# Twenty up-projection tile pairs of the last chunk by seven products of 256 tokens instead of eight

## The edit

For tiles 2 to 21 of the last chunk a pair is taken as a product of 2x2 blocks: two weight tiles (gate, value) by two halves of the inner dimension (four 128-row tiles each), by two halves of the tokens (256 each). Strassen's scheme in Winograd's form gets the four results from seven block products instead of eight, each of 4 x 3 matmuls of 256 columns. Three of the seven use weights as they are, four use sums of weight blocks. These sums are made by GpSimd after its work on the first chunk, kept in DRAM (`up_sums`), loaded in the last chunk into four buffers, and split there by GpSimd into rounded part and remainder. The combinations of the token halves are made by VectorE at the start of the last feed-forward part, rounded by ScalarE, and VectorE makes their remainders. Partial results that two outputs need are copied out of PSUM by ScalarE and added by VectorE. The value half of a pair loads only half of its weight block.

```diff
...
+LAST = CHUNKS - 1
+UNITS = range(2, NF)
+GROUPS = (range(2, FB[1] + 1), range(FB[1] + 1, FB[2] + 1), range(FB[2] + 1, NF))
+H = T // 2
+KH = KD_ // 2
+QUADS = 4
+SUM_STEPS = len(UNITS) * KH
...
+            def load_sum(t, i):
+                m = QUADS * (t - UNITS[0]) + i
+                if m >= QUADS:
+                    sp.wait_ge(m_done, m - QUADS + 1)
+                sp.dma_start(m_stage[m % QUADS][:, :, :].rearrange("p k n -> p (k n)"),
+                             up_sums[t - UNITS[0], SUM_PLACE[i]]).then_inc(m_loaded[m % QUADS], 16)
...
+                if (c, b) in VAL_OF:
+                    load_right_half(n)
+                    load_sum(VAL_OF[c, b], 2)
+                    load_sum(VAL_OF[c, b], 3)
+                else:
+                    load_block(n)
+                if (c, b) in GATE_OF:
...
+                    load_sum(GATE_OF[c, b], 0)
+                    load_sum(GATE_OF[c, b], 1)
...
+            left_low, right_low, left_high, right_high = (up_quad[:, i] for i in range(4))
+            for step in range(SUM_STEPS):
+                pool.wait_ge(quad_loaded, 16 * (step + 1))
+                nc.gpsimd.tensor_tensor(right_high, left_high, right_high, ALU.add).then_inc(quad_step, 1)
+                pool.wait_ge(quad_step, 3 * step + 1)
+                nc.gpsimd.tensor_tensor(left_high, left_low, left_high, ALU.subtract).then_inc(quad_step, 1)
+                pool.wait_ge(quad_step, 3 * step + 2)
+                nc.gpsimd.tensor_tensor(left_low, right_high, left_low, ALU.subtract).then_inc(quad_step, 1)
+                pool.wait_ge(quad_step, 3 * step + 3)
+                nc.gpsimd.tensor_tensor(right_low, right_low, left_low, ALU.subtract).then_inc(quad_summed, 1)
+            for m in range(QUADS * len(UNITS)):
+                at = m % QUADS
+                pool.wait_ge(m_loaded[at], 16 * (m // QUADS + 1))
+                nc.gpsimd.tensor_copy(m_hi[at][:, :, :], m_stage[at][:, :, :]).then_inc(m_rounded, 1)
+                pool.wait_ge(m_rounded, m + 1)
+                for k in range(0, KH, 2):
+                    last = nc.gpsimd.tensor_tensor(m_lo[at][:, k:k + 2], m_stage[at][:, k:k + 2],
+                                                   m_hi[at][:, k:k + 2].bitcast(F32), ALU.subtract)
+                last.then_inc(m_ready, 1)
...
+            def t_round(k):
+                act.wait_ge(t_made, k + 1)
+                copy(t_hi[:, k], t_tmp[:, k % 2], ACT.Copy).then_inc(t_rounded, 1)
+            def keep_first(t):
+                unit = t - UNITS[0]
+                act.wait_ge(p1_done, unit + 1)
+                if unit >= 2:
+                    act.wait_ge(gate_added, unit - 1)
+                copy(first_sums[:, t % 2, 0:H], ps[:, up_bank(t)[1], 0:H], ACT.Copy).then_inc(first_kept, 1)
+            def keep_crossing(t):
+                unit = t - UNITS[0]
+                act.wait_ge(m_done, QUADS * unit + 1)
+                if unit >= 2:
+                    act.wait_ge(crossed, unit - 1)
+                copy(crossing[:, t % 2], ps[:, up_bank(t)[0], H:], ACT.Copy).then_inc(crossing_kept, 1)
+            def keep_second(t):
+                unit = t - UNITS[0]
+                act.wait_ge(m_done, QUADS * unit + 2)
+                copy(first_sums[:, t % 2, H:], ps[:, up_bank(t)[1], 0:H], ACT.Copy).then_inc(first_kept, 1)
+            def gate_tap(t):
+                act.wait_ge(gate_scaled, t + 1)
+                copy(g_conv[:, t % 2], ps[:, up_bank(t)[0]], ACT.Identity, bias=column("ffn_b", t),
+                     scale=column("ffn_w", 3 * t + 2)).then_inc(tap0_ready, 1)
+            def gate_gelu(t):
+                item = LAST * NF + t + 1
+                act.wait_ge(conv3_done, 2 * item)
+                copy(g_act[:, t % 2], g_conv[:, t % 2], ACT.Gelu_apprx_tanh).then_inc(gelu_ready, 1)
+            def mixed_group(group, rounds_last):
+                keep_first(group[0])
+                keep_crossing(group[0])
+                keep_second(group[0])
+                for t in group:
+                    gate_tap(t)
+                    if t + 1 in group:
+                        keep_first(t + 1)
+                    gate_gelu(t)
+                    if t + 1 in group:
+                        keep_crossing(t + 1)
+                        keep_second(t + 1)
+                    if t + 1 in group or rounds_last:
+                        up_round(LAST, t)
...
                             ple_evict(c, 3)
                         mid_square(c, j)
+                    for k in range(KH):
+                        t_round(k)
                     sum_root(PRE, c, D)
...
+                if not more:
+                    for t in range(2):
+                        up(c, t)
+                        up_round(c, t)
+                    mixed_group(GROUPS[0], False)
+                    first_down(c)
+                    up_round(c, FB[1])
+                    mixed_group(GROUPS[1], False)
+                    up_round(c, FB[2])
+                    p_round(c, (c + 1) * NP)
+                    mixed_group(GROUPS[2], True)
+                else:
+                    feed_forward(c)
...
+            def mixed_product(bank, slot_hi, slot_lo, hi, lo, start, stop):
+                nc.tensor.matmul(bank, slot_hi, hi, start=start, stop=False, skip_group_check=True)
+                nc.tensor.matmul(bank, slot_hi, lo, start=False, stop=False, skip_group_check=True)
+                return nc.tensor.matmul(bank, slot_lo, hi, start=False, stop=stop, skip_group_check=True)
+            left, right = ds(0, H), ds(H, H)
+            def left_low_product(t):
+                ready(LAST, _up_block(t))
+                if t >= UNITS[0] + 3:
+                    pe.wait_ge(val_kept, t - UNITS[0] - 1)
+                elif t > UNITS[0]:
+                    pe.wait_ge(ft_ready, LAST * NF + t - 2)
+                slot = PLACE[LAST, _up_block(t)] % SLOTS
+                for k in range(KH):
+                    last = mixed_product(ps[:, up_bank(t)[1], left], w_hi[:, slot, k], w_lo[:, slot, k],
+                                         y_hi[:, k, left], y_lo[:, k, left], k == 0, False)
+                last.then_inc(p1_done, 1)
+            def summed_product(t, i, bank, hi, lo, start, stop):
+                m = QUADS * (t - UNITS[0]) + i
+                pe.wait_ge(m_ready, m + 1)
+                for k in range(KH):
+                    last = mixed_product(bank, m_hi[m % QUADS][:, k], m_lo[m % QUADS][:, k], hi(k), lo(k),
+                                         start and k == 0, stop and k == KH - 1)
+                last.then_inc(m_done, 1)
+            def mixed_unit(t):
+                unit = t - UNITS[0]
+                gate, val = up_bank(t)
+                if t == UNITS[0]:
+                    pe.wait_ge(t_rest, KH)
+                else:
+                    pe.wait_ge(ft_ready, LAST * NF + (t - 2 if t < 5 else t - 1))
+                summed_product(t, 0, ps[:, gate, right], lambda k: t_hi[:, k, 0], lambda k: t_lo[:, k, 0], True, False)
+                pe.wait_ge(first_kept, 2 * unit + 1)
+                summed_product(t, 1, ps[:, val, left], lambda k: t_hi[:, k, 1], lambda k: t_lo[:, k, 1], False, False)
+                slot = PLACE[LAST, _up_block(t)] % SLOTS
+                pe.wait_ge(crossing_kept, unit + 1)
+                for k in range(KH):
+                    last = mixed_product(ps[:, gate, left], w_hi[:, slot, KH + k], w_lo[:, slot, KH + k],
+                                         y_hi[:, KH + k, left], y_lo[:, KH + k, left], False, False)
+                last.then_inc(block_done, 1)
+                pe.wait_ge(first_kept, 2 * unit + 2)
+                summed_product(t, 2, ps[:, val, left], lambda k: t_hi[:, k, 2], lambda k: t_lo[:, k, 2], False, False)
+                summed_product(t, 3, ps[:, gate, right], lambda k: y_hi[:, KH + k, right], lambda k: y_lo[:, KH + k, right],
+                               False, True)
+                ready(LAST, _up_block(t) + 1)
+                pe.wait_ge(crossed, unit + 1)
+                slot = PLACE[LAST, _up_block(t) + 1] % SLOTS
+                for k in range(KH):
+                    last = mixed_product(ps[:, val, left], w_hi[:, slot, KH + k], w_lo[:, slot, KH + k],
+                                         t_hi[:, k, 3], t_lo[:, k, 3], False, k == KH - 1)
+                last.then_inc(block_done, 1)
+            def mixed_group(group):
+                for t in group:
+                    left_low_product(t)
+                    mixed_unit(t)
...
                 by_tile(c, B_UP[0], UP_BANK[0] + UP_BANK[1], y_hi, y_lo, u2_hi, u2_lo, c * KD_)
                 if not more:
                     token_sums(PRE, c)
...
+                    pe.wait_ge(y2_out, c * KD_ + KD_)
+                    pe.wait_ge(ple_out, ple_count(c, 3))
+                    mixed_group(GROUPS[0])
+                    down(c, 0)
+                    mixed_group(GROUPS[1])
+                    down(c, 1)
```

(237 more changed lines are left out.)

37 lines of the change are left out of this document (21 added, 16 removed).

## The computation

```python
u = rms_norm(h, g_pre_ffn[i])
gate, val = jnp.split(u @ w_up[i], 2, axis=-1)          # w_up: 1024 x 5632, D_FF = 2816
gate = causal_depthwise_conv(gate, ffn_dw_w[i], ffn_dw_b[i])   # width 3, over tokens
f = (jax.nn.gelu(gate, approximate=True) * val) @ w_down[i]
h = h + rms_norm(f, g_post_ffn[i])
...
h = h + (p[i] @ w_ple[i]) * jax.nn.sigmoid(h @ w_ple_gate[i])
```

## Where the time went without the edit

| | before |
|---|---|
| median of 3 runs | 2751.67 us (2747.92 to 2752.63) |
| profiled execution: span | 2746.3 us |
| TensorE busy (PE) | 2734.8 us, 100% |
| weight loads busy (PEld) | 2248.3 us, 82% |
| VectorE (DVE), ScalarE (ACT) | 1372.9 us, 50%; 771.8 us, 28% |
| GpSimd (POOL) | 513.5 us, 19%, all of it in the first 12 of 40 slices |
| GpSimd remainder, 128x256 | 380.4 us for 488, 810 ns each |
| GpSimd rounding, 128x1024 | 133.6 us for 122, 1,095 ns each |
| chain that ended last | PE 95%, DMA 2%, POOL 1%, DVE 1% |

### Profiler output for the unedited kernel

One profiled execution on the slowest core, in us unless ns is written; L12 is line 12 of the kernel. 1 busy time (PEld: TensorE's weight loads), 2 busy tenths in 40 slices (PEclk: granted clock), 3 DMA queues, 4 the chain that ended last, 5 costly groups with the idle time before them and its releaser, 6 DMA issues.

```text
span 2746.3 us, 31344 instructions
## 1 busy us (share of the span) xinstructions
PE 2734.8 (100%) x12304; PEld 2248.3 (82%) x12304; DVE 1372.9 (50%) x2259; ACT 771.8 (28%) x1390; POOL 513.5 (19%) x614
## 2 busy tenths in 40 slices
PE   9999999999999999999999999999999999999999
PEld 7888888888888888888888888888888788888887
DVE  8975776643541457663253146665335223613234
ACT  2542421112451232111155133211215512311012
POOL 6667377776420000000000000000000000000000
PEclk9999999999999999999999999999999999999999
DMA  7778787777666555555555655555555555555554
GB/s 294 279 260 297 270 300 291 294 283 283 239 244 232 196 187 208 192 191 197 188 212 195 242 192 202 193 199 187 196 189 202 192 211 195 194 196 195 188 196 171
DMA packets 169491, 609.41 MB, mean 222 GB/s; under 512 B 18816, under 2 KB 19072, under 8 KB 169088
## 3 DMA queue, kind: packets, MB, share of 16 engines
q1 hardware_dynamic: 164592, 597.96, 59.9%
q10 hardware_dynamic: 4752, 9.44, 0.9%
HBM read 469.96 MB, written 137.36 MB: 221 GB/s over the span
## 4 chain that ended last, share of the span: by engine, by line
PE 95%; DMA 2%; POOL 1%; DVE 1%; SPq 0%; ACT 0%; issue 0%; DVEq 0%
PE ps L904 21%; PE ps L906 21%; PE ps L905 21%; PE ps L918 6%; PE ps L914 5%; PE ps L915 5%; PE ps L972 4%; PE ps L973 4%; PE ps L976 4%; DMA w_stage<-in_weights 2%; PE ps L954 1%; PE ps L957 1%; POOL w_lo L493 1%; PE ps L1048 1%; PE ps L1077 1%; PE ps L1067 0%
## 5 line engine op out<-in xcount | busy, mean ns | idle before, releaser
L904 PE MATMUL ps<-y_hi,w_hi 128*128 128x512 f32 x1152 | 448.1, 389 | 0.0
L905 PE MATMUL ps<-y_lo,w_hi 128*128 128x512 f32 x1152 | 448.1, 389 | 0.0
L906 PE MATMUL ps<-y_hi,w_lo 128*128 128x512 f32 x1152 | 448.1, 389 | 0.0
L493 POOL TENSOR_TENSOR w_lo<-w_stage,w_hi 128x256 fp32r<-128x256 f32 x488 | 380.4, 810 | 9.8
L1525 DVE SCALAR_TENSOR_TENSOR ps<-conv_in,col,ps 128x512 f32<-128x512 f32 x460 | 317.6, 750 | 0.8
L905 PEld LDWEIGHTS ps<-y_lo,w_hi 128*128 128x128 f32 x1152 | 216.3, 188 | 45.0
L904 PEld LDWEIGHTS ps<-y_hi,w_hi 128*128 128x128 f32 x1152 | 216.3, 188 | 44.8
L906 PEld LDWEIGHTS ps<-y_hi,w_lo 128*128 128x128 f32 x1152 | 216.3, 188 | 44.7
L904 PE MATMUL ps<-f_hi,w_hi 128*128 128x512 f32 x632 | 247.1, 391 | 0.2 <-DVE acc L1794 0.2
L905 PE MATMUL ps<-f_lo,w_hi 128*128 128x512 f32 x632 | 245.9, 389 | 0.0
L906 PE MATMUL ps<-f_hi,w_lo 128*128 128x512 f32 x632 | 245.9, 389 | 0.0
(11 more groups left out here) (237 smaller groups left out, 4564.2 us busy)
## 6 DMA issues: line engine op xcount, KB each, us to landing
w_hi<-split_weights SPq DMA_DIRECT2D x366, 512.0 KB, 3.2
w_lo<-split_weights SPq DMA_DIRECT2D x366, 512.0 KB, 4.2
w_stage<-in_weights SPq DMA_DIRECT2D x122, 512.0 KB, 3.8
split_weights<-w_hi SPq DMA_DIRECT2D x122, 512.0 KB, 2.8
split_weights<-w_lo SPq DMA_DIRECT2D x122, 512.0 KB, 3.9
x_in<-in_x SPq DMA_DIRECT2D x16, 512.0 KB, 6.1
h<-in_x SPq DMA_DIRECT2D x16, 512.0 KB, 5.8
out_h<-h ACTq DMA_DIRECT2D x32, 256.0 KB, 2.6
```

Source lines behind the costliest of these rows:

```text
L493: last = nc.gpsimd.tensor_tensor(w_lo[:, slot, k:k + 2], w_stage[:, slot, k:k + 2], w_hi[:, slot, k:k + 2].bitcast(F32), ALU.subtract)
L904: nc.tensor.matmul(bank, w_hi[:, slot, kk], hi, start=start, stop=False)
L905: nc.tensor.matmul(bank, w_hi[:, slot, kk], lo, start=False, stop=False)
L906: return nc.tensor.matmul(bank, w_lo[:, slot, kk], hi, start=False, stop=stop)
```

## On the chip

New time over old: 1.0069, so slower.

| | before | changed |
|---|---|---|
| median | 2751.42 us (2747.92 to 2752.63) | 2770.14 us (2765.91 to 2772.36) |
| ratio | | 1.0069, 95% interval 1.0055 to 1.0084 |
| span of the profiled execution | 2746.3 us | 2769.0 us |

The change makes the kernel 18.7 us slower. The two profiled executions lie 22.7 us apart; 3.1 us of that is there before the last feed-forward part begins, mostly in TensorE's waits of the first 700 us (8.2 us in all instead of 5.4), and the executions of one kernel spread by as much. So I count from a common point, the last four matmuls of tiles 0 and 1 in the last chunk (start at 2350.74 us before, 2353.83 us after): from there to the end it is 395.6 us before and 415.2 us after, 19.6 us more.

The account below looks back on a forecast made before the run. The prediction took TensorE to set the time where the change acts. It summed 26.5 us lost at the first pair, 3 for the end and clock, minus 8.5 over 19 pairs: 21 us more, 2772 us, range 2758 to 2792.

Parts of the forecast that it names:

- first mixed pair: Start of the last feed-forward part: the first changed pair ends at 2389.5 instead of 2363 us, 26.5 us lost.
- the other 19 pairs: Last chunk, pairs after the first: each takes about 0.45 us less on TensorE, 8.5 us less over 19 pairs.
- The two waits: First changed pair: TensorE waits for VectorE's combinations before the norm, then for ScalarE's first-product copy, made after rounding tile 1.
- The combinations: VectorE, after the last squares and before the rest of the norm: about 3.6 us per inner part, 14 us in all.
- What a pair gives back: TensorE, last chunk: 84 matmuls at 0.122 to 0.125 us, 10.25 to 10.5 us a pair instead of 10.85, about 0.45 less.
- The rival: 256-column matmuls cost half of 512, 0.113 us; 26 us back, time about 2752; chance within 0.08, faster 0.06.
- The end: Behind the last pair: the longer chain adds about 1 us.
- The lower clock: TensorE after the two waits: a lower clock costs perhaps 2 us.
- The steady part: Later pairs: ScalarE's and VectorE's copies fit beside the next products; GpSimd needs some 9.5 us a pair, just under TensorE's time.

## Afterwards

### Why the prediction was right

The kernel became slower, by 18.7 us where 21 was forecast, for the forecast reason: **the main cause is that the first of the twenty changed (mixed) pairs of the last chunk ends 31 us later than its plain counterpart, because TensorE waits twice there, 15.7 us for VectorE's token combinations and 11.8 us for ScalarE's copy of its first product, while the 19 pairs behind it give back 15 us.** Counted in the two traces from the last matmuls of tiles 0 and 1 to the end of the kernel:

| part | forecast | measured | how |
|---|---|---|---|
| first mixed pair | +26.5, and 2 for a lower clock | +31.1 | 43.3 us from that point to the pair's end instead of 12.2 |
| the other 19 pairs | -8.5 | -15.2 | 10.08 us each (84 x 0.120) instead of 10.88 (48 x 0.227) |
| end | +1 | +3.7 | 93.2 us behind the last pair instead of 89.5 |
| sum | +21 | +19.6 | by medians +18.7 |

- **The two waits.** The forecast put the combinations on the path, because VectorE makes them between the last squares and the remainder that the norm's sum needs, and it put the copy of the first product behind tile 1's rounding on ScalarE. Both held, and runs show that each is a cause of its own: without the combinations (and so without the right output) the kernel took 2754.8 us, 15.3 less; with the copies and the crossing sum ahead of tile 1, and the combinations left, it took 2763.8 us, 6.4 less; with both it took 2747.6 us, 22.5 less. The two waits account for the whole loss and more. No run makes the combinations elsewhere, behind the norm's sum for instance, so whether they could be hidden is open.
- **The combinations were sized too low,** 14 us where the trace shows 17.2 (2353.97 to 2371.1 us). Taken alone they do take 14.3 us: that is what they took with GpSimd's splits of the weight sums held back until they were done. GpSimd starts to split the first sums at 2349.5, beside them and the last squares, and until 2360.7 VectorE's 256-column operations take 0.71 to 0.94 us instead of 0.48. The missed term is two engines slowing each other at that moment; with the splits held back TensorE's first wait was 11.2 us instead of 15.7.
- **What a pair gives back was sized too low as well,** 0.45 us instead of 0.80. The forecast took 0.122 to 0.125 us for a matmul of 256 columns, from two neighbouring shapes; it is 0.120, and two to five thousandths of a microsecond over 84 matmuls make 0.2 to 0.4 us. The term that counts for the reader: halving the columns did not halve the distance (0.120 against 0.227 us), so seven eighths of the work became 93% of the time. What sets the 0.120 us is open: in attention, matmuls of only 128 columns took 0.120 us each as well, and the weight loads are busy 60.00 of 60 us in the steady part.
- **The rival.** The strongest way to no loss was 256 columns at half the price of 512. At 0.113 us a pair would take 9.5 us and the 19 pairs would give back 26; they gave back 15.2. (The time given for this rival, 2752, leaves out the forecast's own 3 us for the end and the clock; with them it is 2755.) On this point the Trainium skill, page "TensorE: Matmul & The Clock Gate", section "Back-to-back issue gap", has a formula for the isolated gap; an estimate by it is 109 ns for 256 columns and 216 for 512. The measured 120 and 227 lie 11 above both; the measurement decides.
- **The end.** The forecast said about 1 us from the longer VectorE chain behind the last pair. That was the wrong cause: no wait for that chain is longer than before. TensorE waits 1.8 us there for a weight block, whose slot is released later relative to the pair's end than before, and soon after it seven distances between matmuls of 512 columns are 0.43 us instead of 0.23, at a granted clock of 0.50, which makes about 1.6 us more. The load came late by 1.1 to 1.8 us in every profiled run with mixed pairs, and in the four where the clock did not fall there the end was 90.9 to 91.3 us instead of 89.5.
- **The lower clock** was forecast as 2 us. Behind the two waits the granted clock is 0.50, and 25 distances between matmuls are 0.21 us instead of 0.12, with one of 0.38 and one of 0.19 beside them: 2.7 us more.
- **The steady part** went as forecast: no gap between TensorE's products from tile 3 to tile 21 within a group, and GpSimd busy 48 us of 60, which is 8 us a pair where the forecast had 9.5.

So the total is close also because two terms of the loss were too low (the first pair by 2.6 us, the end by 2.7) and the gain was too low by 6.7. The mechanism is shown by the runs; the closeness of the sum is partly chance.

### What to carry to other kernels

Before an algorithm with fewer products is put at a boundary between phases, find what makes its first operands: here the vector work in front of a reduction cost 15.3 us, as much as the 19 pairs behind it gave back (15.2). An in-order engine that serves old and new work decides when the new work may go on; list its queue in order and ask what each entry waits for. And a smaller product has a price of its own: measure the distance between two matmuls of the new shape, since 7/8 of the work was 93% of the time here.

### What the runs showed of the hardware

VectorE and GpSimd slowed each other here when both read SBUF: VectorE's 128x256 operations on two SBUF tensors took 0.71 to 0.94 us beside GpSimd's splits and 0.48 without them, VectorE's 512-column scaling of one SBUF tensor took 0.82 to 0.95 us instead of 0.48, and a pair of GpSimd's remainders took 1.64 to 2.21 us beside them and 1.41 to 1.45 us while VectorE was idle or read PSUM. A tiny operation shows how:

```profile
2399.02 0.65 DVE L2077 TENSOR_TENSOR g_conv<-g_conv,ffn_edge 128x2 f32<-128x2 f32 x1
2398.21 1.44 POOL L602 TENSOR_TENSOR m_lo<-m_stage,m_hi 128x256 fp32r<-128x256 f32 x2
```

VectorE's addition of two columns, 0.16 us in the median of 88 in the kernel before, took 0.65 us and ended at 2399.67, with GpSimd's remainder (2399.65): it waited rather than ran slowly. The Trainium skill, page "SBUF — State Buffer", section "SBUF: two separate sides", says that the two share one pair of ports, which a VectorE operation in a 2-port mode or with two SBUF inputs, or a GpSimd operation, holds for the whole instruction while the other waits; the trace agrees with that, with these numbers.

After the wait of 1.8 us at the end the granted clock was 0.50 (2678.6 to 2681.8 us, with TensorE busy again from 2677.8). After waits of 1.1 to 1.5 us at the same place in the four other profiled runs with mixed pairs it did not fall: their 512-column matmuls went on at 0.23 us. Why it fell in the one and not in the others is open.
